# Stationary float32 weights in the second layer, and the order of a state-space mixer's turns, on eight cores of a Trainium2

## The chip, the cores and the metric

The kernel runs on the 8 NeuronCores of one Trainium2 chip. Each core computes the 64 output frames of one chunk; nothing is exchanged between cores. A core has five engines with queues of their own: PE (TensorE, matmuls; PEld is its weight load), DVE (VectorE), ACT (ScalarE), POOL (GpSimd) and SP, which here only issues DMAs. The metric is the device time in microseconds (us) of the slowest core.

## The reference

Two layers over 16 meta tokens and 512 frames, width 1024. Layer 0 is a diagonal complex state-space mixer (S5) with a GLU and a gated FFN; layer 1 is sliding-window attention on keys and values projected once, and another FFN. Cut to what the change touches:

```python
D_MODEL, CHUNK, N_HEADS, HEAD_DIM, FFN_DIM, CONV_WIDTH = 1024, 64, 16, 64, 2816, 3
def s5_mixer(u, ...):                       # layer 0
    bu = einsum('blgh,gph->blgp', ug, b_bar)                   # input maps
    _, states = associative_scan(_ssm_combine, (a, bu), axis=1)
    y = einsum('blgp,ghp->blgh', states, c).real + d_skip * u
    g = gelu(y); val, gate = split(g @ w_glu, 2); return val * sigmoid(gate)
def window_sink_attention(hn, k, v, w_q, sinks, w_o):          # layer 1
    q = hn @ w_q                            # 1024 x 1024, float32
    ...                                     # softmax over 3 chunks of keys and a sink
    return o @ w_o                          # 1024 x 1024, float32
def conv_ffn(h, w_up, conv_w, w_down):
    up = h @ w_up                           # 1024 x 5632, float32
    up = causal_depthwise_conv(up, conv_w)  # width 3: a frame needs its 2 predecessors
    gate, val = split(up, 2)
    return (silu(gate) * val) @ w_down      # 2816 x 1024
# each layer: h = h + mixer(rms_norm(h)); h = h + conv_ffn(rms_norm(h)); at the end a final rms_norm
```

## The kernel before

Channels lie on the 128 partitions (KD = 8 tiles of 128), tokens along the row. The engines' programs are written out by hand, each in its own block; semaphores order them, so the place of an instruction in its engine's program is the order in which it runs.

**The mixer.** The 32 pairs of groups go in NB = 8 blocks. For a block, DVE forms input maps (`in_map`), PE turns them by 12 transposes (`input_map`, L890; two parts, of 8 and 4), ACT copies them out of PSUM (`map_copy`, L623), PE makes the sums that enter the recurrence (`additions`, L903, 32 matmuls), DVE turns and scans them (`states`, L1416 to L1430), PE makes a small kernel (`kernels`, L917 to L924), which goes through DRAM and comes back as Toeplitz tiles, and PE makes the outputs two turns later (`outputs`, L939 and L945). A loop over turns on PE and one on ACT fix the order; DVE alternates `in_map(b + 2)` and `states(b)`. `additions(b)` waits for ACT's copy of all three planes of block b's map and for DVE to have read the sums of b - 1; `states(b)` waits for `additions(b)`. After the last block follow transposes (L959), gelu and the GLU's matmuls (L992, L993), then FFN 0 and the keys and values.

**Layer 1** needs 64 own tokens and 2 past ones for the convolution: NQ = 66. Queries, output projection and the six pieces of the up projection (five of 512 + 512 columns, one of 256 + 256) are plain float32. Their weights arrive in tiles of 1 MB (`big`), 18 of them in rotation, and are the moving operand: `packed_own` (L1060) holds 64 own tokens stationary on half the columns of the array, gates on one half and values on the other, 512 weights moving; `packed_past` (L1068) repeats the pass for the past tokens with 32 stationary columns on each quarter and 256 moving. So results have tokens on partitions, and what needs channels on partitions is turned back by transposes (`turned`, L1075 and L1077): the queries once, the residual stream once, each piece of the up projection once, one piece late. The scale of the RMS norm is one number for a partition there. The residual enters the output projection's sum by 16 matmuls with an identity (`residual_rows`). ACT and DVE scale each piece out of PSUM, wait for the transposes and copy again, then do the convolution (ACT the first tap, DVE two), silu and the product. The down projection (L1256) takes the result as stationary.

In the records a float32 matmul shows as two weight loads and two matmuls, a float32 transpose as one of each.

Of the kernel before, what the change touches and what calls it, by code (L numbers as in the profile page):

```python
# [21 lines left out]
ALU = mybir.AluOpType  # L22
# [17 lines left out]
NB = 8  # L40
# [65 lines left out]
ROWS = P // 4  # L106
# [43 lines left out]
def trunk(nc, par_small, par_keep, par_s5, consts, uraw, h0, dist_in, fin_gain, w_glu, w_up0, w_dn0, w_kv, w_q, w_o,  # L150
# [119 lines left out]
    qtok, qpast = z.put("qtok", D // 2), z.put("qpast", D // 4)  # L270
# [18 lines left out]
    h1, h1_past = z.put("h1", D // 2), z.put("h1_past", D // 4)  # L289
    fold2, fold4 = z.put("fold2", P), z.put("fold4", P)  # L290
# [3 lines left out]
    utok = [z.put(f"utok{n}", 512) for n in range(2)]  # L294
    upast = [z.put(f"upast{n}", 256) for n in range(2)]
# [5 lines left out]
    rq = [stat[:, n:n + 1] for n in (0, 1)]  # L301
    rv = [stat[:, n:n + 1] for n in (2, 3)]
    r1, ssq1 = stat[:, 4:6], stat[:, 6:8]
# [6 lines left out]
    with ctx:  # L310
# [38 lines left out]
        q_copied, qt_full, qt_copied, score_full, score_done, negm_ready, exp_done, p_ready = (  # L349
            sem(n) for n in ("q_copied", "qt_full", "qt_copied", "score_full", "score_done", "negm_ready",  # L350
                             "exp_done", "p_ready"))
        pt_full, pt_copied, ot_full, ot_copied, ssq1_done, r1_full, r1_read, r1_ready, x1_full, x1_done = (
            sem(n) for n in ("pt_full", "pt_copied", "ot_full", "ot_copied", "ssq1_done", "r1_full", "r1_read",
                             "r1_ready", "x1_full", "x1_done"))
        up_copied, past_copied, ut_full, tap1_done, conv1_done, silu1_done, actt_done = (
            sem(n) for n in ("up_copied", "past_copied", "ut_full", "tap1_done", "conv1_done", "silu1_done",
                             "actt_done"))
        sink_ready, past_scaled, fold_ready, h1_copied, h1_past_copied, own_back, past_back = (
            sem(n) for n in ("sink_ready", "past_scaled", "fold_ready", "h1_copied", "h1_past_copied",
                             "own_back", "past_back"))  # L360
# [29 lines left out]
        o1, o1_past = ps[:, 6, :], ps[:, 7, 0:256]  # L390
        up_ps = lambda j: ps[:, 6 * (j % 2), :]
        up_past = lambda j: ps[:, 6 * (j % 2) + 1, 0:256]
        turned_own = lambda bank, q, tiles: ps[:, bank, 0:tiles * P].rearrange("p (m q n) -> p q m n", m=tiles, q=2)[:, q]

        def turned_past(bank, q, tiles):

            per = tiles // 2
            return ps[:, bank, 0:per * P].rearrange("p (i g n) -> p g i n", i=per, g=4)[:, 2 * q:2 * q + 2, :, 0:PAST]

        def past_cols(o, q, tiles):  # L400

            per = tiles // 2
            return o[:, q, 0:tiles, 0:PAST].rearrange("p (g i) n -> p g i n", i=per)

        by_half = lambda o: o.rearrange("p (q m) n -> p q m n", q=2)
        y1 = ps[:, 3, :]
        r1_ps, ssqf_ps = ps[:, 5, 0:2], ps[:, 4, 0:1]
# [151 lines left out]
        def _(eng):  # L559
# [110 lines left out]
            for i in range(NB + LAG):  # L670
                if i == NB - 2:
                    kern_copy(NB - 1)
                if i + 1 < NB:
                    map_copy(i + 1, (0, 1))
                if i < NB - 2:
                    for b in kernels_in(i):
                        kern_copy(b)
                if i >= LAG:
                    y_copy(i - LAG)
                if i + 1 < NB:  # L680
                    map_copy(i + 1, (2,))
# [115 lines left out]
            eng.wait_ge(big_used, B_O)  # L797
            eng.wait_ge(col_read, 1)
            run(qtok[:, :], ps[:, 6, :], ACT.Copy, scale=rq[0]).then_inc(q_copied, 1)
            eng.wait_ge(qt_full, 1)  # L800
            for q in range(2):
                ins = run(by_half(qt)[:, q, :, PAST:NQ], turned_own(4, q, 4), ACT.Copy)
            ins.then_inc(qt_copied, 1)
# [9 lines left out]
            eng.wait_ge(big_used, B_UP)  # L813
            run(h1[:, :], o1, ACT.Copy).then_inc(h1_copied, 1)
            eng.wait_ge(h1_copied, 1)
            run(junk[:, :], h1[:, :], ACT.Square, accum_out=ssq1[:, 0:1])
            eng.wait_ge(h1_past_copied, 1)
            run(osb[:, 0:256], h1_past[:, :], ACT.Square, accum_out=ssq1[:, 1:2]).then_inc(ssq1_done, 1)
            eng.wait_ge(r1_full, 1)
            run(r1, r1_ps, ACT.Sqrt, scale=1.0 / D, bias=eps[:, :]).then_inc(r1_read, 1)  # L820
            eng.wait_ge(r1_ready, 1)

            def piece_copy(j):
                eng.wait_ge(big_used, piece_end(j))
                if j >= 2:
                    eng.wait_ge(ut_full, j - 1)
                run(utok[j % 2][:, 0:FW[j]], up_ps(j)[:, 0:FW[j]], ACT.Copy, scale=r1[:, 0:1]).then_inc(up_copied, 1)

            def piece_taps(j):
                eng.wait_ge(ut_full, j + 1)  # L830
                n = FW[j] // P
                if j >= 1:
                    eng.wait_ge(conv1_done, 2 * j)
                run(u66[:, :, 0:n, PAST:NQ], ps[:, 4, 0:FW[j]].rearrange("p (m q n) -> p q m n", m=n, q=2), ACT.Copy
                    ).then_inc(own_back, 1)
                eng.wait_ge(own_back, j + 1)
# [14 lines left out]
            for j in range(len(FW)):  # L851
                piece_copy(j)
                piece_taps(j)
                piece_silu(j)
# [10 lines left out]
        def _(pe):  # L865
# [98 lines left out]
            for i in range(NB + LAG):  # L964
                if SBB <= i < NB - 1:
                    additions(i)
                if i == NB - 2:
# [5 lines left out]
                if i < NB - 2:  # L973
                    for b in kernels_in(i):
                        kernels(b)
                if i >= LAG and i != NB - 1:
                    outputs(i - LAG)
                if i + 1 < NB:
                    input_map(i + 1, (2,))
# [77 lines left out]
            def packed_own(own, x, k, weights, width, start, stop):  # L1057

                for q in range(2):
                    ins = mm(own[q * CHUNK:(q + 1) * CHUNK, 0:width], x[:, k, PAST:NQ],  # L1060
                             weights[:, q * width:(q + 1) * width], start=start, stop=stop)
                return ins

            def packed_past(past, x, k, weights, width, start, stop):

                for g in range(4):
                    part = slice(g * width // 2, (g + 1) * width // 2)
                    ins = mm(past[g * ROWS:(g + 1) * ROWS, 0:width // 2], x[:, k, 0:ROWS], weights[:, part],  # L1068
                             start=start, stop=stop)
                return ins  # L1070

            def turned(bank, own, past_bank, past, tiles):

                for n in range(tiles):
                    tr(ps[:, bank, n * P:(n + 1) * P], own[:, n * P:(n + 1) * P], ident)  # L1075
                for i in range(tiles // 2):
                    ins = tr(ps[:, past_bank, i * P:(i + 1) * P], past[:, i * P:(i + 1) * P], ident)  # L1077
                return ins
# [4 lines left out]
            for k in range(KD):  # L1083
# [13 lines left out]
            at = Q0 - DN0  # L1097
            for q in range(2):
                mm(col_ps(0, slice(q * CHUNK, (q + 1) * CHUNK)), rinv[0:1, at + PAST:at + NQ], one, start=True, stop=True)
            for g in range(4):  # L1100
                mm(col_ps(1, slice(g * ROWS, (g + 1) * ROWS)), rinv[0:1, at:at + ROWS], one, start=True, stop=True)
# [19 lines left out]
            def query_transposes():  # L1121
                pe.wait_ge(q_copied, 1)
                pe.wait_ge(past_scaled, 1)
                pe.wait_ge(kt_done, 2)
                turned(4, qtok, 5, qpast, 4).then_inc(qt_full, 1)

            def scores(quad):
                pe.wait_ge(qt_copied, 2)
# [31 lines left out]
            def residual_rows():  # L1160

                for k in range(4):
                    for c in range(2):
                        mm(o1[c * CHUNK:(c + 1) * CHUNK, k * P:(k + 1) * P], h[:, 4 * c + k, Q0 + PAST:WTOK], ident,
                           start=k == 0, stop=False)
                for i in range(2):
# [675 lines left out]
```

## Time and profile before

| | |
|---|---|
| Median of 3 runs | 467.8 us (465.84 to 469.42) |
| Profiled execution | 464.68 us, span of its slowest core 462.9 us |
| Spans of the cores | 460.8 to 462.9 us |
| PE busy | 414.4 us of 462.9 |
| DVE, ACT busy | 319.8 us, 244.6 us |
| Mean granted TensorE clock of the cores | 0.959 to 0.972 |
| HBM read | 97.40 MB |

PE's busy time is the union of its records. A record's length contains the way through the array, so two that follow each other overlap: the rate of a stream is read from the spacing of starts, not from the mean length. The stages on the slowest core: mixer from 41 to 103 us, GLU to 143, FFN 0 and keys to 322, queries to 333, attention and output projection to 371, up projection from 372.7 to 436.7, down projection to 457.

### The profile page before, as it was taken

What the parts mean: (1) busy time and instruction counts of PE and PEld (TensorE: products, weight loads), DVE (VectorE), ACT (ScalarE), POOL (GpSimd) and SP (SyncE); (2) the same over time, 40 slices, a digit from 0 to 9 for tenths busy, and PEclk for the clock granted to TensorE, in tenths of its full rate; (3) what the DMA queues carried; (4) which work ended last, traced back from release to release, by engine and by line L of the source; (5) the groups of instructions that cost most, each with busy time, mean ns of one, the idle gap of its engine ahead of it and who ended that gap; (6) DMA issues with size and microseconds to landing.
All of it is one profiled execution on the core that took longest, in us unless ns stands there. A gap on an engine that the chain in (4) does not pass through costs nothing.

```text
span 462.9 us, 10478 instructions; the slowest of 8 cores (460.8 to 462.9 us)
## 1 busy us (share of the span) xinstructions
PE 414.4 (90%) x4209; PEld 328.0 (71%) x4209; DVE 319.8 (69%) x699; ACT 244.6 (53%) x480; POOL 23.5 (5%) x25
## 2 busy tenths in 40 slices
PE   0835798989996999999999999999978989999995
PEld 0614677779996999999999999998564434444531
DVE  6997899878886799999999957665057213333421
ACT  1595232369656587888888756564035124333320
POOL 2002254200000000000000000000000000000000
PEclk9975999999999799999999999999995999999999
DMA  8910464439984179889897798768819999999200
GB/s 203 335 60 1 92 125 95 94 61 282 353 259 151 50 222 306 261 259 308 253 296 229 237 297 253 220 222 253 299 52 309 341 346 312 318 348 344 110 1 23
DMA packets 30684, 99.32 MB, mean 215 GB/s; under 512 B 3563, under 2 KB 13101, under 8 KB 25261
## 3 DMA queue, kind: packets, MB, share of 16 engines
q1 hardware_dynamic: 29117, 96.07, 67.8%
q10 hardware_dynamic: 1520, 2.58, 1.7%
q8 instruction: 34, 0.56, 0.5%
q14 instruction: 13, 0.11, 0.1%
HBM read 97.40 MB, written 1.25 MB: 213 GB/s over the span
## 4 chain that ended last, share of the span: by engine, by line
PE 85%; DVE 6%; ACT 6%; issue 2%; DMA 1%; ACTq 0%
PE ps L992 30%; PE ps L993 14%; PE ps L1060 12%; PE ps L1068 6%; PE ps L1256 4%; PE ps L903 4%; PE ps L890 3%; PE ps L945 2%; PE ps L917 1%; ACT win L623 1%; PE ps L1075 1%; PE ps L939 1%; PE ps L1031 1%; PE ps L1145 1%; PE ps L1157 1%
## 5 line engine op out<-in xcount | busy, mean ns | idle before, releaser
L1464 DVE TENSOR_TENSOR w_lo<-raw,w_hi 128x1024 fp32r<-128x1024 f32 (+1 forms) x88 | 105.0, 1197 | 24.4 <-ACT w_hi L666 24.1
L992 PE MATMUL ps<-xu,w_hi 128*128 128x424 f32 x352 | 109.6, 375 | 3.4 <-DVE xu L1513 3.4
L666 ACT ACTIVATE w_hi<-raw 128x1024 fp32r<-128x1024 f32 (+1 forms) x88 | 90.9, 1036 | 27.6 <-PE ps L993 27.3
L993 PE MATMUL ps<-xu,w_lo 128*128 128x212 f32 x352 | 92.4, 262 | 0.0
L992 PEld LDWEIGHTS ps<-xu,w_hi 128*128 128x128 f32 x352 | 67.5, 192 | 5.6 <-issue 3.7
L993 PEld LDWEIGHTS ps<-xu,w_lo 128*128 128x128 f32 x352 | 68.4, 194 | 0.0
L992 PE MATMUL ps<-act,w_hi 128*128 128x420 f32 x176 | 53.2, 368 | 0.0
L993 PE MATMUL ps<-act,w_lo 128*128 128x210 f32 x176 | 45.5, 259 | 0.0
L992 PE MATMUL ps<-xg,w_hi 128*128 128x432 f32 x128 | 39.7, 373 | 0.0
L993 PEld LDWEIGHTS ps<-act,w_lo 128*128 128x128 f32 x176 | 33.6, 191 | 0.0
L992 PEld LDWEIGHTS ps<-act,w_hi 128*128 128x128 f32 x176 | 33.0, 188 | 0.5
L993 PE MATMUL ps<-xg,w_lo 128*128 128x216 f32 x128 | 33.4, 261 | 0.0
L890 PE MATMUL ps<-cst,win_t 128*128 128x128 f32 x96 | 16.2, 312 | 16.0 <-ACT win L623 9.7
L890 PEld LDWEIGHTS ps<-cst,win_t 128*128 128x128 f32 x96 | 11.9, 158 | 19.6 <-ACT win L623 6.8
L1693 DVE SCALAR_TENSOR_TENSOR cv<-u,keep,cv 128x64 f32<-128x64 f32 x88 | 18.8, 280 | 9.1 <-ACT cv L842 8.7
L992 PEld LDWEIGHTS ps<-xg,w_hi 128*128 128x128 f32 x128 | 24.0, 188 | 1.3
L993 PEld LDWEIGHTS ps<-xg,w_lo 128*128 128x128 f32 x128 | 24.4, 191 | 0.0
L1743 POOL TENSOR_TENSOR cpow<-lam,c 128x512 f32<-128x512 f32 x18 | 20.0, 1140 | 44.9 <-DVE cpow L1402 23.0
L872 PE MATMUL ps<-usq,cst 128*128 128x272 f32 x32 | 10.6, 508 | 12.9 <-ACT usq L570 12.9
L623 ACT ACTIVATE win<-ps 128x512 f32<-128x512 f32 x24 | 13.5, 596 | 15.6 <-PE ps L890 15.0
L903 PE MATMUL ps<-u,win 128*64 128x67 f32 x512 | 18.2, 234 | 2.7 <-ACT win L623 2.7
L903 PEld LDWEIGHTS ps<-u,win 128*64 128x64 f32 x512 | 17.1, 147 | 4.5 <-ACT win L623 3.7
(314 smaller groups left out, 691.2 us busy)
## 6 DMA issues: line engine op xcount, KB each, us to landing
raw<-w_up SPq DMA_DIRECT2D x44, 512.0 KB, 5.6
raw<-w_glu SPq DMA_DIRECT2D x16, 512.0 KB, 10.6
raw<-w_dn SPq DMA_DIRECT2D x16, 448.0 KB, 5.3
big_act<-w_up SPq DMA_DIRECT2D x7, 1024.0 KB, 12.2
big<-w_up SPq DMA_DIRECT2D x6, 1024.0 KB, 18.6
big_raw<-w_up SPq DMA_DIRECT2D x5, 1024.0 KB, 13.7
big<-w_dn SPq DMA_DIRECT2D x5, 1024.0 KB, 15.7
toep<-kern_scratch SPq DMA_DIRECT2D x64, 64.0 KB, 2.8
```

The source lines that it names most:

```text
L623: run(win[:, b % NWB, n].rearrange("p q s -> p (q s)"), map_ps[n], ACT.Copy).then_inc(map_copied, 1)
L666: run(w_hi[:, s % NSPL, 0:n], raw_of(s), ACT.Copy).then_inc(hi_done, 1)
L890: ins = tr(map_ps[n][:, q * P:(q + 1) * P], win_t[:, b % 2, n, q].rearrange("p t h -> p (t h)"), ident)
L903: ins = mm(flat[t * S:(t + 1) * S, v_cols(r * PB + q)], win[:, b % NWB, n, q, t * S:(t + 1) * S], u5[:, 2 * (PB * b + q) + t, 0:NV], start ...
L992: mm(acc_of(a, 2 * n), hi, x[:, k, :, :].rearrange("p e n -> p (e n)"), start=start, stop=False)
L993: return mm(acc_of(a, n), lo, x[:, k, 0, 0:n], start=False, stop=stop)
L1060: ins = mm(own[q * CHUNK:(q + 1) * CHUNK, 0:width], x[:, k, PAST:NQ], weights[:, q * width:(q + 1) * width], start=start, stop=stop)
L1068: ins = mm(past[g * ROWS:(g + 1) * ROWS, 0:width // 2], x[:, k, 0:ROWS], weights[:, part], start=start, stop=stop)
L1256: ins = mm(y1[c * CHUNK:(c + 1) * CHUNK, :], actt[:, k, :], big[n % len(big)][:, at:at + 512], start=False, stop=k == KF - 1)
L1464: tt(w_lo[:, s % NSPL, n], raw_of(s)[:, n], f32(w_hi[:, s % NSPL, n]), ALU.subtract).then_inc(lo_done, 1)
L1693: ins = stt(c, u66[:, q, n, t:t + CHUNK], cw[:, 1, t, m:m + 1], c, ALU.mult, ALU.add)
L1743: ins = tt(cpow[:, b % NCP, n], powers(b, part, 1), terms(c0, b, part), ALU.mult)
```

## The change

Two edits that don't touch each other.

1. In the mixer's loops, on PE: the sums (`additions`) stand first in each turn from turn 1 on (before: from turn 4 on), the second part of the next block's input maps stands ahead of the outputs rather than behind them, and the last kernel stands behind the first part of the maps as in every other turn. On ACT the copy of that second part stands ahead of the copy of the outputs.
2. In layer 1 the operands change places: `by_weights` holds a 128 x 128 float32 block of weights stationary and moves all 66 tokens, 8 matmuls for each k where there were 2 + 4. Channels come out on partitions. The transposes, the residual's matmuls and the copies back go; DVE scales the queries and each piece straight out of PSUM by a row of the inverse norms, adds the residual itself, and the sum of squares is taken by 8 matmuls with a matrix of ones. The first entry of the residual into the down projection becomes 8 matmuls.

```diff
             for i in range(NB + LAG):
-                if SBB <= i < NB - 1:
+                if 1 <= i < NB - 1:
                     additions(i)
-                if i == NB - 2:
-                    kernels(NB - 1)
                 if i + 1 < NB:
                     input_map(i + 1, (0, 1))
-                if i < SBB:
+                if i == 0:
                     additions(i)
-                if i < NB - 2:
-                    for b in kernels_in(i):
-                        kernels(b)
+                for b in kernels_in(i):
+                    kernels(b)
+                if i + 1 < NB:
+                    input_map(i + 1, (2,))
                 if i >= LAG and i != NB - 1:
                     outputs(i - LAG)
-                if i + 1 < NB:
-                    input_map(i + 1, (2,))
...
+            def by_weights(bank, x, k, weights, width, start, stop):
+
+                tiles = width // P
                 for q in range(2):
...
+                    for n in (range(tiles)[::-1] if stop else range(tiles)):
+                        at = q * width + n * P
+                        ins = mm(ps[:, bank + q, n * NQ:(n + 1) * NQ], weights[:, at:at + P], x[:, k, :],
+                                 start=start and n == 0, stop=stop and n == 0)
                 return ins
...
-                packed_own(o1, xq, k, two_k(n, k), 512, k == 0, k == KD - 1)
-            for k in range(KD):
-                n = B_Q + k // 2
-                ins = packed_past(o1_past, xq, k, two_k(n, k), 512, k == 0, k == KD - 1)
+                ins = by_weights(Q_BANK, xq, k, two_k(n, k), 512, k == 0, k == KD - 1)
...
-            query_transposes()
-            residual_rows()
             scores(0)
...
-                    packed_own(up_ps(j), x1f, k, weights(k), w, k == 0, k == KD - 1)
-                    if k == 1:
-                        between()
-                for k in range(KD):
-                    ins = packed_past(up_past(j), x1f, k, weights(k), w, k == 0, k == KD - 1)
+                    ins = by_weights(up_bank1(j), x1f, k, weights(k), w, k == 0, k == KD - 1)
                     if k % per == per - 1:
                         ins.then_inc(big_used, 1)
+                    if j == 0 and k == 3:
+                        first_scales()
...
+                for k in range(KD):
+                    ins = mm(r1_ps, ones[:, :], sqx[:, k, :], start=k == 0, stop=k == KD - 1)
...
             dve.wait_ge(big_used, B_UP)
...
             for q in range(2):
...
+                four = slice(4 * q, 4 * q + 4)
+                tt(h1[:, four, :], tiles_ps(O_BANK + q, 4), h[:, four, Q0:WTOK], ALU.add).then_inc(h1_ready, 1)
+                dve.wait_ge(h1_ready, q + 1)
+                tt(x1f[:, four, :], h1[:, four, :], gain(G_FFN1)[:, four, None].to_broadcast([P, 4, NQ]), ALU.mult
+                   ).then_inc(x1_done, 1)
...
+                    ins = tt(u66[:, q, 0:n, :], tiles_ps(up_bank1(j) + q, n), r1[:, None, :].to_broadcast([P, n, NQ]),
+                             ALU.mult)
```

The first place is PE's program in the mixer, one turn from one block of sums to the next (`u_91`, `win`: sums; `cst,win_t`: map transposes; `cpow`, `c_89`, `skip`: kernel; `toep`, `zst`: outputs). Before, turn 5:

```order
L903 MATMUL ps<-u_91,win 64x67 x32
L890 MATMUL ps<-cst,win_t 128x128 x8
L917 MATMUL ps<-cpow,bpad 32x112 x12
L921 MATMUL ps<-c_89,bpad 32x16 x8
L924 MATMUL ps<-skip,cst 32x16 x4
L939 MATMUL ps<-toep,u_91 32x128 x8
L945 MATMUL ps<-cpow,zst 32x128 x32
L890 MATMUL ps<-cst,win_t 128x128 x4
```

Of the change:

```order
L855 MATMUL ps<-u_91,win 64x67 x32
L842 MATMUL ps<-cst,win_t 128x128 x8
L869 MATMUL ps<-cpow,bpad 32x112 x12
L873 MATMUL ps<-c_89,bpad 32x16 x8
L876 MATMUL ps<-skip,cst 32x16 x4
L842 MATMUL ps<-cst,win_t 128x128 x4
L891 MATMUL ps<-toep,u_91 32x128 x8
L897 MATMUL ps<-cpow,zst 32x128 x32
```

The last four transposes moved ahead of the outputs; the next sums follow the outputs directly.

The second place is PE's program where the output projection ends and the first piece of the up projection begins (`ot`: attention output, `x1f`: normed input, `big_...`: a tile of weights). Before:

```order
L1060 MATMUL ps<-big_raw_169,ot 64x512 x4
L1068 MATMUL ps<-big_raw_169,ot 32x256 x8
L1075 MATMUL ps<-cst,h_158 128x128 x4
```

```order
L1060 MATMUL ps<-big_raw_170,x1f 64x512 x4
L1231 MATMUL ps<-stat,fold_160 128x1
L1231 MATMUL ps<-stat,fold_161 128x1
L1060 MATMUL ps<-big_act_144,x1f 64x512 x4
```

Of the change:

```order
L1012 MATMUL ps<-ot,big_raw_163 128x66 x16
L1012 MATMUL ps<-x1f,big_raw_164 128x66 x16
L1012 MATMUL ps<-x1f,big_act_142 128x66 x16
L1132 MATMUL ps<-sqx,ones 128x66 x8
L1012 MATMUL ps<-x1f,big_act_143 128x66 x16
```

A tile of weights is now used by 16 matmuls of 128 x 66 in one place, where it was used by 4 of 64 x 512 and, later in the piece, 8 of 32 x 256; no transpose stands between the two projections.

## Rows read from the trace of the kernel before

**Rows 1.** The page, busy time of each engine, its share, and instructions.
```profile
PE 414.4 (90%) x4209; PEld 328.0 (71%) x4209; DVE 319.8 (69%) x699; ACT 244.6 (53%) x480; POOL 23.5 (5%) x25
```

**Rows 2.** Two windows: length, busy us of PE, PEld, DVE, ACT, POOL, clock, DMA share, GB/s.
```profile
350.00:360.00 10.00, 10.00 (x84) 5.14 (x86) 6.71 (x21) 5.13 (x22) 0.00 (x0) 0.65 0.98 305
400.00:410.00 10.00, 10.00 (x98) 4.28 (x96) 4.37 (x19) 2.19 (x8) 0.00 (x0) 1.00 1.01 350
```

**Rows 3.** Timeline of PE in the mixer: start, us, operation, records, idle and releaser.
```profile
50.67 1.06 PE L890 MATMUL ps<-cst,win_t 128*128 128x128 f32 x8 [0.93 <-ACT win L623]
...
79.05 2.09 PE L903 MATMUL ps<-u,win 128*64 128x67 f32 x64 [0.69 <-ACT win L623]
81.06 1.09 PE L890 MATMUL ps<-cst,win_t 128*128 128x128 f32 x8
82.08 0.78 PE L917 MATMUL ps<-cpow,bpad 128*32 128x112 f32 x24
...
84.77 0.66 PE L890 MATMUL ps<-cst,win_t 128*128 128x128 f32 x4
86.11 2.09 PE L903 MATMUL ps<-u,win 128*64 128x67 f32 x64 [0.69 <-ACT win L623]
...
93.32 2.09 PE L903 MATMUL ps<-u,win 128*64 128x67 f32 x64 [0.69 <-ACT win L623]
```

**Rows 4.** Timeline of DVE in the mixer: first step of three states, one input map.
```profile
74.11 0.72 DVE L1416 TENSOR_TENSOR zrot<-ps,phase 128x536 f32<-128x536 f32 x1 [0.27 <-PE ps L903]
...
78.73 1.75 DVE L1396 TENSOR_TENSOR win_t<-lam,bbar 128x1536 f32<-128x1536 f32 x1
81.18 0.72 DVE L1416 TENSOR_TENSOR zrot<-ps,phase 128x536 f32<-128x536 f32 x1 [0.70 <-PE ps L903]
...
95.46 0.72 DVE L1416 TENSOR_TENSOR zrot<-ps,phase 128x536 f32<-128x536 f32 x1 [2.50 <-PE ps L903]
```

**Rows 5.** Timeline of PE from the queries to the first scores.
```profile
322.31 7.09 PE L1060 MATMUL ps<-big,xq 128*64 128x512 f32 x32
...
332.92 0.28 PE L1099 MATMUL ps<-ones,rinv 1*64 1x1 f32 x4
...
333.29 0.53 PE L1103 MATMUL ps<-ones,rinv 1*128 1x1 f32 x4
...
336.68 0.60 PE L1075 MATMUL ps<-cst,qtok 128*128 128x128 f32 x4
...
339.03 0.93 PE L1134 MATMUL ps<-kt,qt 64*66 64x210 f32 x8
```

**Rows 6.** Timeline of PE: streams with 128 stationary columns and few moving.
```profile
319.65 0.27 PE L995 MATMUL ps<-xkv,w_hi 128*128 128x210 f32 x1
...
322.11 0.28 PE L996 MATMUL ps<-xkv,w_lo 128*128 128x210 f32 x1
...
362.99 0.69 PE L1145 MATMUL ps<-cst,prob 66*128 66x66 f32 x8
...
374.60 0.61 PE L1231 MATMUL ps<-stat,fold 128*128 128x1 f32 x4
```

**Rows 7.** Timeline of PE, second quarter of the output projection, and its end.
```profile
359.46 1.94 PE L1060 MATMUL ps<-big,ot 128*64 128x512 f32 x8
...
362.32 0.74 PE L1157 MATMUL ps<-pt,v 128*64 128x66 f32 x16
...
369.48 1.07 PE L1068 MATMUL ps<-big_raw,ot 128*32 128x256 f32 x16
...
372.73 1.94 PE L1060 MATMUL ps<-big_raw,x1f 128*64 128x512 f32 x8 [0.59 <-DVE x1f L1665]
```

**Rows 8.** Timeline of PE, end of the up projection and start of the down projection.
```profile
436.73 1.12 PE L1246 MATMUL ps<-h,cst 128*128 128x512 f32 x2
...
439.65 0.44 PE L1075 MATMUL ps<-cst,utok 128*128 128x128 f32 x2
...
440.13 1.94 PE L1256 MATMUL ps<-big_raw,actt 128*64 128x512 f32 x8
```

More of the change, by code:

```diff
@@ L288, in trunk @@
     z = Zone(Z_XA, KD * 2 * LOC)
-    h1, h1_past = z.put("h1", D // 2), z.put("h1_past", D // 4)
-    fold2, fold4 = z.put("fold2", P), z.put("fold4", P)
+    h1 = z.put("h1", KD * NQ)[:].rearrange("p (k n) -> p k n", k=KD)
+    fold2 = z.put("fold2", P)
     Z_PT = z.col
@@ L293, in trunk @@
     z = Zone(Z_PT, 2 * HEADS * NQ)
-    utok = [z.put(f"utok{n}", 512) for n in range(2)]
-    upast = [z.put(f"upast{n}", 256) for n in range(2)]
+    sqx = z.put("sqx", KD * NQ)[:].rearrange("p (k n) -> p k n", k=KD)
+    r1 = z.put("r1", NQ)
     fgain = z.put("fgain", D // 2)
@@ L386, in trunk @@
         stat_ps = lambda n: ps[:, 3, 0:n]
[L390 to L405, printed above, removed]
+        tiles_ps = lambda bank, n: ps[:, bank, 0:n * NQ].rearrange("p (i t) -> p i t", i=n)
+        Q_BANK, O_BANK = 6, 6
+        up_bank1 = lambda j: (0, 6)[j % 2]
         y1 = ps[:, 3, :]
-        r1_ps, ssqf_ps = ps[:, 5, 0:2], ps[:, 4, 0:1]
+        r1_ps, ssqf_ps = ps[:, 2, 0:NQ], ps[:, 4, 0:1]
         score_ps = lambda s: ps[0:NQ, s % 2, s % 4 // 2 * KEYS:(s % 4 // 2 + 1) * KEYS]
@@ L811, in _ @@
             pt_copy(3)
[L813 to L818, printed above, removed]
-            eng.wait_ge(r1_full, 1)
[L820 to L827, printed above, removed]
-            def piece_taps(j):
[L830 to L836, printed above, removed]
+            for q in range(2):
+                eng.wait_ge(h1_ready, q + 1)
+                run(sqx[:, 4 * q:4 * q + 4, :], h1[:, 4 * q:4 * q + 4, :], ACT.Square).then_inc(ssq1_done, 1)
+            eng.wait_ge(r1_full, 1)
+            run(r1[:, :], r1_ps, ACT.Sqrt, scale=1.0 / D, bias=eps[:, :]).then_inc(r1_read, 1)
+            def piece_taps(j):
+                eng.wait_ge(up_scaled, j + 1)
                 if j >= 1:
@@ L1201, in _, with piece @@
             output_projection(3)
-            pe.wait_ge(h1_copied, 1)
-            pe.wait_ge(h1_past_copied, 1)
-            turned(2, h1, 3, h1_past, 4).then_inc(x1_full, 1)
-            def piece(j, between):
+            def piece(j):
                 w = FW[j]
                 if j >= 2:
-                    pe.wait_ge(up_copied, j - 1)
-                    pe.wait_ge(past_copied, j - 1)
+                    pe.wait_ge(up_scaled, j - 1)
                 per = BIG // (2 * w)
@@ L1591, in _ @@
             ins.then_inc(col_read, 1)
-            dve.wait_ge(col_read, 2)
-            ts(qpast[:, :], o1_past, rq[1], None, ALU.mult).then_inc(past_scaled, 1)
-            dve.wait_ge(qt_full, 1)
-            for q in range(2):
-                ins = copy(past_cols(by_half(qt), q, 4), turned_past(5, q, 4))
-            ins.then_inc(qt_copied, 1)
+            dve.wait_ge(col_read, 1)
             def values_scaled():
@@ L1652, in _ @@
             part = lambda t, a, n: t[:, None, a:a + n].to_broadcast([P, P // n, n])
[L1653 to L1654 removed]
+            tt(cut2(fold2, CHUNK), part(ident, 0, CHUNK), part(ident, CHUNK, CHUNK), ALU.add).then_inc(fold_ready, 1)
             outputs_copy(3)
             dve.wait_ge(big_used, B_UP)
[L1659 removed]
@@ L1687, in conv1 @@
+                ins.then_inc(up_scaled, 1)
             def conv1(j, q):
```

144 lines of the change are left out of this document (33 added, 111 removed).

## The prediction

> **What bounds the kernel now.** I read the busy time of the engines first: PE is busy 414.4 us of 462.9 [rows 1], more than any other. In the up projection it has no idle time at all: the window 400 to 410 shows PE busy 10.00 of 10.00 at the full clock of 2.4 GHz, with the DMA share at 1.01 and DVE and ACT below half [rows 2]. Two things could bound it there, so I read the timeline of PE: its records follow each other without a wait for a tile of weights, so the matmuls set the pace and the transfers just keep up. In the mixer the timeline shows a wait of 0.69 us ahead of each block of sums, ended by ACT's copy of the input maps [rows 3], and behind it DVE waiting 0.27, 0.70 and 2.50 us for those sums [rows 4]: there PE's order is on the path. The number that decides this case is the spacing of starts in a stream whose stationary operand has 128 float32 columns, and three streams of the trace give it [rows 6].
>
> **The change, part by part.**
>
> *Spacing.* After the change PE has one kind of work in the queries, the output and the up projection: load 128 float32 columns, move 66. The trace of before doesn't show this pair; its neighbours on both sides do. With 1 column moving, four records take 0.61 us, of which the last one's length is some 0.25: three steps of 0.12 [rows 6]. With 210 columns moving, the starts at 319.65 and 322.11 are 22 steps apart, 0.112 each [rows 6]. The moving side grew from 1 to 210 columns and the step didn't grow: the weight load sets it, at 0.112, and it runs beside the matmul before. 66 lies between 1 and 210, so I take 0.112, with 0.109 and 0.120 as ends.
> The Trainium skill (TensorE: Matmul & The Clock Gate, LDWEIGHTS) puts a load at columns / 1.2 ns, 107 ns for 128, whatever the rows; by that the sum would end 5 us lower. The trace agrees within 5% and shows the handover on top.
>
> *How many.* A float32 matmul is two records. Queries 8 x 8 = 64 matmuls, output the same, up 8 x 44 = 352, sum of squares 8: 488 matmuls, 976 records, 976 x 0.112 = 109.3 us. What they replace: queries 322.31 to 332.92, 10.6 us [rows 5]; output, four quarters of 359.46 to 362.32 = 2.86 us, 11.4 us [rows 7]; up projection with its transposes and first scales 372.73 to 436.73, 64.0 us [rows 7, 8]. Together 86.0. **Cost 23.3 us**, all on the path, since PE has no slack there.
> The old pass used its columns better: it loaded 64 or 32 columns for 512 or 256 moving and ran two or four such passes side by side. The Trainium skill (TensorEngine Tiling (Array Packing), When to Use Tiling) advises against this edit: where one side has 64 or fewer, it is to be the stationary one, with column tiling. At 66 tokens that is the shape of before; the sum above agrees with it, by rows.
>
> *What goes.* The small matmuls of the own and past scales, 332.92 to 333.29: 0.4 us. Query transposes and the residual's matmuls, 336.68 to 339.03: 2.4 us [rows 5]; DVE now scales the queries out of PSUM, two steps of 264 columns, hidden by the 3.4 us in which PE makes the first half of the values (333.29 to 336.68), so the scores come at once; without that cover it would cost about 1 us. The last piece's transposes in the down projection, 439.65 to 440.13: 0.5 us [rows 8]. Between output and up projection PE stood from 370.5 (369.48 + 1.07) to 372.73 [rows 7]: a copy, transposes, a scaling. Now DVE does two steps of 264 columns for the first half, each some 0.4 us (half of the 0.72 of 536 columns in [rows 4]), and with the handovers 1.1 us: 1.1 us less. Together **4.4 us gained**. The other half, the squares on ACT and the scales have until k = 3 of the first piece and later, 7 us behind. The residual in the down projection (8 matmuls for one, 1.1 us now [rows 8]) I cost at nothing; 16 records at 0.112 would be 0.7 more at most.
>
> *First quarter of the output projection.* It lies in a stretch whose granted clock is 0.65 on the mean, part at 1.2 GHz, which came after PE waited for the softmax [rows 2]. That wait stays. A stream that takes longer has more of itself there: 0.5 us, between 0 and 2.
>
> *Covers of the rest.* DVE and ACT per piece: their windows are under half full now [rows 2], the steps for a piece become fewer, and a piece grows from 11.6 to 128 x 0.112 = 14.3 us. DMA: a tile of 1 MB is needed every 3.6 us (32 records), where 350 GB/s bring one in 3.0 [rows 2]. And it is released when its 16 matmuls are done, where it waited for the second pass over the piece. So transfers fall back behind PE and give nothing.
>
> *The mixer.* From sums to sums a turn takes 86.11 - 79.05 = 7.06 us [rows 3]. Its work: 79.05 to 84.77 = 5.7, and four transposes, half of the eight's 1.02: 6.2. The rest is the copy of the last maps, which nothing covers. With the outputs (1.9 us) between those transposes and the next sums, it is covered, and the turn falls to 6.2. Count on from the second block of sums: they come where 50.67 has the maps, at 50.7; the turn without outputs takes 2.0 + 1.0 + 0.8 and the copies behind them, about 5.6; five turns of 6.2 follow; the last sums begin at 87.3 instead of 93.32: 6.0 earlier. Is DVE next? States take 78.73 - 74.11 = 4.6 and an input map 1.75 [rows 4], 6.35 a turn; from 53.3 on, the last states could begin at 88.0, while the last sums end at 87.3 + 2.1 = 89.4. So PE still sets it, by 1.4 us. On ACT the copy of the outputs stands 0.6 us later, and PE needs it a turn later. The last kernel's way through DRAM has three outputs' time. All that follows (outputs, gelu, GLU) hangs on the last states and moves with them. Upper end 6.0, lower end only the four waits of 0.69, 2.8; I take **5.4 gained**, since PE's stream has small stalls that I haven't modelled.
>
> **Sum:** 464.7 (the profiled execution) + 23.3 - 4.4 + 0.5 - 5.4 = 478.7 us. That execution stands 3.1 under the median of the three runs, so I put the forecast between: **480 us**.
>
> **Rivals.**
> 1. *The load runs at the transposes' rate: faster than before.* Eight transposes with 128 and 82 stationary columns and 66 moving take 0.69 us, some 0.067 a step [rows 6], so the array can be filled quicker than 0.112. If plain float32 were loaded so, 976 x 0.067 = 65 us, 21 less than before; transfers at 3.0 us a tile would then take back about 6, and the time is near 440. It decides from 0.098 on: (86.0 + 4.4 - 0.5 + 5.4) / 976. Against it: the rows with 1 and with 210 columns, which are no transposes. 3%.
> 2. *Load and matmul don't overlap.* Then a step is 0.112 and the 66 columns, together about 0.17, and the sum 57 us higher: 536. The Trainium skill (TensorE: Matmul & The Clock Gate, The mechanism) says so: a load overlaps with matmuls in flight only when the row group differs, and here it never does. Against it: 210 columns move within the step of 0.112. 3%.
> 3. *The granted clock falls in the stream,* as the array moves columns for only half of each step. At 1.2 GHz the step doubles: each 10 us of work cost 10 more, all of it 588, a fifth of it some 500. For it: the 0.65 of the window 350 to 360 [rows 2]. Against it: PE had idled ahead of that, and here it has no pause; the mixer's short matmuls keep the full clock. 4%.
> 4. *The new order in the mixer does nothing,* because another wait stands behind ACT's: a map not yet made by DVE, or the outputs waiting for a Toeplitz tile. Then 485. For it: DVE would be only 1.4 us from the path. 6%.
> 5. *Everything small goes well:* step 0.104, mixer 6.0, and the difference is within the noise, 468 to 472. 2%.
>
> **The numbers.** The forecast's own case has 82%. Its bounds: step 0.109 to 0.120 is -3 to +8, the mixer -0.6 to +2.6, the first quarter -0.5 to +1.5, executions differ by some 3. Range 472 to 490, which takes in rival 4 and leaves out 1, 2, most of 3. About 1% is what a measurement of this kernel can tell from no change. Faster by more than 1%: rival 1, 0.03. Within 1%: rival 5 and a little, 0.03. Slower: 0.94.
>
> **What would show it.** The stream of 128 x 66 in steps of 0.112, PE's window full at clock 1.00; up projection 80 us; queries to first scores 1 us longer than the 16.7 of before; 1.1 us between output and up projection; in the mixer no wait for ACT ahead of the sums, turns of 6.2 to 6.4 us, the last states 5 to 6 us earlier. Wrong if the step lies elsewhere than 0.109 to 0.120, if PE waits for tiles of weights, or if DVE's turn comes out longer than PE's.

## The result: 22% slower, in the clock

| | before | changed |
|---|---|---|
| Median | 469.49 us of 6 (465.84 to 486.98) | 582.57 us of 6 (572.88 to 593.09) |
| Ratio | | 1.225, 95% interval 1.219 to 1.231 |
| Profiled execution | 464.68 us | 573.31 us |
| Spans of the cores | 460.8 to 462.9 us | 549.7 to 571.4 us |
| Mean granted clock of the cores | 0.959 to 0.972 | 0.803 to 0.832 |

In part of the executions of every kernel the cores of a die run slower; the ratios leave these out, so some medians below lie above their profiles, and the profiled 573.31 us of the changed kernel lies with its undisturbed ones (572.88 and 573.79).

Two rows of the page of the changed kernel: the busy times, to be held against [rows 1], and the granted clock in 40 slices of 14.3 us, in tenths:

```profile
PE 521.7 (91%) x4338; PEld 487.8 (85%) x4338; DVE 319.8 (56%) x688; ACT 235.1 (41%) x462; POOL 23.5 (4%) x25
...
PEclk9959999999799999999999997555555555555589
```

PE's busy time grew by 107 us for 129 records more; DVE's did not. The windows of the slowest core, with the columns of [rows 2]:

```profile
330.00:340.00 10.00, 10.00 (x90) 9.92 (x90) 0.90 (x4) 0.00 (x0) 0.00 (x0) 1.00 0.62 216
350.00:360.00 10.00, 8.73 (x59) 7.56 (x59) 8.24 (x22) 6.56 (x29) 0.00 (x0) 0.50 1.00 300
400.00:410.00 10.00, 10.00 (x49) 10.00 (x49) 0.57 (x1) 0.32 (x1) 0.00 (x0) 0.50 0.48 182
530.00:540.00 10.00, 10.00 (x49) 10.00 (x48) 4.60 (x19) 2.45 (x9) 0.00 (x0) 0.50 0.01 2
550.00:560.00 10.00, 10.00 (x48) 3.21 (x46) 0.00 (x0) 0.00 (x0) 0.00 (x0) 1.00 0.00 0
```

At 330 the queries run 90 records in 10 us at 2.4 GHz. From about 349 on the clock is 0.50, 1.2 GHz, and in the up projection PE, busy for all of the window, makes 49. It gets 2.4 GHz back at about 547, in the down projection. On the timeline of PE:

```profile
323.78 1.46 PE L1012 MATMUL ps<-xq,big 128*128 128x66 f32 x12
...
338.13 0.52 PE L1031 MATMUL ps<-ones,rinv 1*128 1x1 f32 x4
...
347.73 0.93 PE L1058 MATMUL ps<-kt,qt 64*66 64x210 f32 x8 [1.32 <-DVE prob L1503]
350.52 1.14 PE L1069 MATMUL ps<-cst,prob 66*128 66x66 f32 x8 [1.86 <-DVE prob L1519]
352.41 1.20 PE L1081 MATMUL ps<-pt,v 128*64 128x66 f32 x16 [0.75 <-ACT pt L770]
...
356.08 7.04 PE L1012 MATMUL ps<-ot,big 128*128 128x66 f32 x32
...
390.79 7.09 PE L1012 MATMUL ps<-x1f,big_raw 128*128 128x66 f32 x32 [0.99 <-DVE x1f L1553]
...
462.53 41.17 PE L1012 MATMUL ps<-x1f,big 128*128 128x66 f32 x192
503.49 20.69 PE L1012 MATMUL ps<-x1f,big_raw 128*128 128x66 f32 x96
...
544.59 1.97 PE L1140 MATMUL ps<-cst,h 128*64 128x128 f32 x16
```

The queries take 338.13 - 323.78 = 14.35 us for 128 records, 0.112 each. In the softmax PE waits three times, 1.32, 1.86 and 0.75 us. Behind it the same pair takes (503.49 - 462.53) / 192 = 0.213. Output and up projection with the sum of squares have 848 records; 848 x (0.213 - 0.112) = 86 us.

Cores 5 and 6 show more: they got the clock back for 20.5 us and lost it again. Core 5:

```profile
357.09 3.73 PE L1012 MATMUL ps<-ot,big 128*128 128x66 f32 x32
```

```profile
356.00:357.00 1.00, 1.00 (x9) 0.82 (x8) 0.70 (x3) 0.13 (x2) 0.00 (x0) 0.50 0.87 262
357.00:358.00 1.00, 1.00 (x12) 1.00 (x10) 0.97 (x3) 0.66 (x2) 0.00 (x0) 0.98 0.99 303
...
360.00:370.00 10.00, 10.00 (x117) 9.72 (x116) 2.37 (x7) 2.34 (x10) 0.00 (x0) 1.00 1.00 320
370.00:380.00 10.00, 8.62 (x76) 8.28 (x74) 1.94 (x5) 2.13 (x3) 0.00 (x0) 0.88 0.99 385
380.00:390.00 10.00, 10.00 (x49) 10.00 (x48) 0.00 (x0) 0.00 (x0) 0.00 (x0) 0.50 0.79 320
```

The clock was back at 357.0, when the output projection began (357.09); on core 6 it was back at 351.2, where that began at 351.27. So the 66-column stream brought the clock back on none of the eight cores: it went on at the clock at which it began. The loss, at 377.5, lies 1.1 us behind the start of the up projection at 376.39; ahead of that start PE had waited 0.99 us, and 0.39 ahead of the last quarter of the output projection.

The Trainium skill (TensorE: Matmul & The Clock Gate, Part 1: The HAM clock gate) ties the clock to how busy PE has been and says that activity releases the throttle. The fall in the softmax, where PE waits three times, agrees. The up projection does not: from 390.79 to 547 us PE has no wait at all, is busy 10.00 of 10.00 in the windows above, and stays at 0.50. The measurement decides.

**The mixer** lost its waits for ACT ahead of the sums from 62.20 us on, and gained others. PE of the changed kernel, against [rows 3]:

```profile
62.20 1.62 PE L855 MATMUL ps<-u,win 128*64 128x67 f32 x48
64.32 0.69 PE L855 MATMUL ps<-u,win 128*64 128x67 f32 x16 [0.50 <-issue]
...
69.64 0.70 PE L897 MATMUL ps<-cpow,zst 64*32 64x128 f32 x30 [0.79 <-issue]
70.26 2.09 PE L855 MATMUL ps<-u,win 128*64 128x67 f32 x64
...
73.31 0.78 PE L869 MATMUL ps<-cpow,bpad 128*32 128x112 f32 x24
74.30 0.29 PE L873 MATMUL ps<-c,bpad 128*32 128x16 f32 x13 [0.21 <-issue]
...
79.05 1.51 PE L855 MATMUL ps<-u,win 128*64 128x67 f32 x45 [1.18 <-issue]
...
93.20 0.51 PE L897 MATMUL ps<-cpow,zst 64*32 64x128 f32 x9 [1.28 <-issue]
93.64 2.09 PE L855 MATMUL ps<-u,win 128*64 128x67 f32 x64
...
101.31 0.65 PE L891 MATMUL ps<-toep,u 128*32 128x128 f32 x16 [0.79 <-DMA toep<-kern_scratch]
```

"issue" is a gap in which PE waits for nothing that the profile shows. The last sums begin at 93.64, where [rows 3] has 93.32. The gaps are regular: from 69.64 to 74.30 lie 30 + 64 + 8 + 24 = 126 matmul records (the 8 are transposes of maps), and the other distances are 126, 127 or twice that; with its weight load each record is two instructions. From 60 to 100 us PE has 1,128 matmul records, and the page of that window shows nine packets of one queue:

```profile
q8 instruction: 9, 0.15, 1.4%
```

1,128 / 9 = 125. In the trace the six gaps from 64.32 to 93.20 end 2.3 to 2.8 us after a packet of that queue begins. So I read the gaps as PE waiting for its next block of some 256 instructions.

### The profile page after: what moved, and what is told of

Same layout as the page of the kernel before. It is cut to its first block, busy times and chain, and to the rows that moved or that the text cites. A ratio compares the mean times of both kernels' runs of the same rounds, so it can differ in the third digit from the quotient of the medians.

```text
span 571.4 us, 10677 instructions; the slowest of 8 cores (549.7 to 571.4 us)
## 1 busy us (share of the span) xinstructions
PE 521.7 (91%) x4338; PEld 487.8 (85%) x4338; DVE 319.8 (56%) x688; ACT 235.1 (41%) x462; POOL 23.5 (4%) x25
## 4 chain that ended last, share of the span: by engine, by line
PE 86%; DVE 5%; ACT 4%; issue 2%; DMA 2%; SPq 1%; ACTq 0%
PE ps L1012 34%; PE ps L941 24%; PE ps L942 11%; PE ps L1149 3%; PE ps L855 3%; PE ps L842 2%; PE ps L897 1%; PE ps L1081 1%; PE ps L1069 1%; PE ps L869 1%; SPq L494 1%; ACT win L602 1%; DMA toep<-kern_scratch 1%; DMA kern_scratch<-kern 1%; PE ps L980 1%
## 5 line engine op out<-in xcount | busy, mean ns | idle before, releaser
L1565 DVE TENSOR_TENSOR u<-ps,r 128x264 f32<-128x264 f32 (+1 forms) x12 | 4.4, 404 | 106.1 <-PE ps L1012 106.1
L795 ACT ACTIVATE cv<-u,keep 128x64 f32<-128x64 f32 x44 | 11.2, 336 | 119.6 <-DVE u L1565 119.6
L1012 PE MATMUL ps<-x1f,big_act 128*128 128x66 f32 x224 | 48.4, 421 | 0.0
L1012 PEld LDWEIGHTS ps<-x1f,big_act 128*128 128x128 f32 x224 | 48.1, 333 | 0.0
L1012 PE MATMUL ps<-x1f,big 128*128 128x66 f32 x192 | 41.2, 421 | 0.0
L1012 PEld LDWEIGHTS ps<-x1f,big 128*128 128x128 f32 x192 | 41.1, 333 | 0.0
L1012 PE MATMUL ps<-x1f,big_raw 128*128 128x66 f32 x160 | 34.8, 421 | 1.0 <-DVE x1f L1553 1.0
L1012 PEld LDWEIGHTS ps<-x1f,big_raw 128*128 128x128 f32 x160 | 34.4, 333 | 1.2 <-DVE x1f L1553 1.2
L1012 PE MATMUL ps<-x1f,big_spl 128*128 128x66 f32 x128 | 27.5, 421 | 0.0
```

The lines of the kernel that those rows point to most:

```text
L795: ins = run(cv[q][:, n * CHUNK:(n + 1) * CHUNK], u66[:, q, n, PAST:NQ], ACT.Copy, scale=cw[:, 1, PAST, m:m + 1])
L1012: ins = mm(ps[:, bank + q, n * NQ:(n + 1) * NQ], weights[:, at:at + P], x[:, k, :], start=start and n == 0, stop=stop and n == 0)
```

## Experiments

**1. The mixer's order alone**, on the kernel before:

```diff
-                if SBB <= i < NB - 1:
+                if 1 <= i < NB - 1:
```

and the other edits of part 1.

> The kernel before with the new order in the mixer alone. Theory A (PE's instruction supply eats the gain): the gaps that the trace puts down to issue lie 256 PE records apart and end 2.3 to 2.8 us after an instruction fetch begins; without the waits for ACT the supply has no time to catch up, so of the 6.0 us that the order frees most goes into such gaps: 462 to 468 us, ratio 0.985 to 1.002. Rival B (the forecast's reading): 5.4 us less, ratio 0.988, on every core alike. Rival C: the new order has part in the 100 us, which would show as a ratio over 1.05.

Measured: ratio 1.001 (0.998 to 1.005), profiled execution 467.98 us. The edit is worth nothing, which is the time that theory A gave. Over the eight cores, from 45 us to the start of GLU, means in us:

| | GLU starts | waits for ACT | issue | waits for a transfer |
|---|---|---|---|---|
| before | 103.2 | 6.5 | 0.6 | 0.1 |
| order alone | 103.7 | 2.8 | 2.7 | 1.1 |

3.7 us of waits went, 3.1 came back as gaps of issue and as waits for the Toeplitz tiles.

**2. Layer 1's operands alone**, on the kernel before: `by_weights` and all of part 2.

> The kernel before with the new operands in layer 1 alone. Theory A (the granted clock): all of the loss is here, 568 to 578 us, with the clock at 0.50 through the up projection and a step of 0.213 us. Rival B (the two edits act together): under 520.

Measured: median 575.59 us, ratio 1.228 (1.219 to 1.237); clock 0.50 from about 350 us for 194 to 198 us on seven cores, the eighth getting it back for some 20 us (355.1 to 375.6, its output projection beginning at 355.21). All of the loss is here.

**3. The same matmuls with 128 columns moving**, 62 of them padding:

```diff
-                        ins = mm(ps[:, bank + q, n * NQ:(n + 1) * NQ], weights[:, at:at + P], x[:, k, :],
+                        ins = mm(ps[:, bank + q, n * P:(n + 1) * P], weights[:, at:at + P], x[:, k, :],
```

with `x` 128 tokens wide; the 62 are older tokens or zeros.

> The changed kernel with 128 moving columns in place of 66 in the queries, output and up projection (the 62 others are older tokens or zeros and are not read); weight loads and instruction count stay. At full clock a load takes 0.107 us and 128 float32 columns in two passes the same, so the step stays near 0.112. Theory A (PE's array moves columns for too little of each step, so the full clock is not granted): the clock comes back to 1.00 after the softmax and the whole takes 470 to 488 us. Rival B (weight loads back to back, whatever moves, keep it down, or once it has fallen it stays): clock 0.50, step 0.213 or more, 570 to 590 us.

Measured: ratio 1.037 (1.027 to 1.047), profiled execution 483.86 us; every core has a clock of 0.962 to 0.970. The queries, and core 0 behind the softmax:

```profile
324.65 14.47 PE L1013 MATMUL ps<-xq,big 128*128 128x128 f32 x128
```

```profile
354.00:358.00 4.00, 4.00 (x26) 4.00 (x25) 3.38 (x9) 2.42 (x10) 0.00 (x0) 0.59 0.98 305
358.00:362.00 4.00, 4.00 (x51) 3.81 (x50) 1.56 (x4) 0.93 (x5) 0.00 (x0) 1.00 1.00 324
```

The queries take what 66 columns took at this clock, and the clock lost in the softmax is back by 358 us, some three microseconds into the output projection, which begins at 354.37. On the other cores it is back between that start and 4 us behind it, and stays. Nearly twice the columns makes the kernel 89 us faster. The forecast's sum without the mixer's gain, 478.7 + 5.4 = 484.1, lies 0.2 us from this time.

**4. Each load as two of 64 columns**, on the two halves of the array:

```diff
+                        for c in (0, CHUNK):
+                            ins = mm(ps[c:c + CHUNK, bank + q, n * NQ:(n + 1) * NQ],
+                                     weights[:, at + c:at + c + CHUNK], x[:, k, :],
```

> The changed kernel with each block of 128 weight columns loaded as two of 64 on the two halves of the array, same 66 moving tokens, twice the matmuls. In the mixer's sums two such loads with 67 moving take 0.059 us a pair where a full load takes 0.112. Theory A (loads on different halves run side by side, and both halves moving keep the clock): clock 1.00 after the softmax, step of a pair 0.059 to 0.065, the up projection then waits for the DMAs, the end comes about 3.0 us a tile behind the transfers: 440 to 462 us, less than both kernels. Rival B (the loads share one path in this use, or the clock stays down): a pair of halves takes 0.112 at full clock or 0.21 at 1.2 GHz, 478 or 570 us and more. Rival C (the instruction supply, 256 records per fetch, becomes the bound): fetches back to back, some 3.7 us for 256 records, up projection 41 us or more with issue gaps.

Measured: ratio 1.012 (1.003 to 1.021), profiled execution 473.77 us. The queries and a stretch of the up projection:

```profile
323.55 7.53 PE L1013 MATMUL ps<-xq,big 128*64 128x66 f32 x245
333.57 0.64 PE L1013 MATMUL ps<-xq,big 128*64 128x66 f32 x11 [2.49 <-issue]
...
380.78 4.60 PE L1013 MATMUL ps<-x1f,big_act 128*64 128x66 f32 x128 [0.32 <-issue]
387.80 0.98 PE L1013 MATMUL ps<-x1f,big_act 128*64 128x66 f32 x22 [2.42 <-issue]
...
395.36 5.89 PE L1013 MATMUL ps<-x1f,big_spl 128*64 128x66 f32 x128 [2.97 <-issue]
402.87 3.17 PE L1013 MATMUL ps<-x1f,big_spl 128*64 128x66 f32 x86 [1.61 <-issue]
```

A pair of half loads costs about 7.3 / 122 = 0.060, half of the 0.112 of one full load, so loads on the two halves run side by side. But twice the records are issued, and each 128 of them meet a gap, some 7 us apart, while the transfers of the weights fill the DMA (share 1.00). From 370 to 445 us these gaps add up to 12 to 21 us on the eight cores, in kind what rival C expected, though a block takes nearer 7 us than its 3.7. The gain in the array goes to them and, on the two slowest cores, to a clock of 0.81 (last section): cores 0 and 1 have spans of 470.2 and 472.0 us, the others 460.4 to 467.5. It is the fastest form of the new operands, and not faster than before.

It also says something on the clock. With 66 columns moving behind each half load all eight cores got the clock back within 4 us of the output projection's start (core 4: start at 351.30, clock 1.00 from 353.8 on; cores 0 and 1 only to 0.81), though most lost it again for a few microseconds later. So 66 moving columns alone do not keep the clock at 0.50; behind full loads of 128 columns they never brought it back.

**5. The queries four times over**, for a long 66-column stream that starts at 2.4 GHz:

```diff
-            for k in range(KD):
+            for again, k in [(r, k) for r in range(4) for k in range(KD)]:
```

> The changed kernel with its first stream, the queries, issued four times over (512 records of 128x128 float32 loads with 66 moving columns instead of 128; the sums are those of the last pass, so nothing else changes). In the changed kernel the one pass ran from 323.8 to 338.1 us, .112 us a record, at a granted clock of 1.00, and the clock fell to .50 only in the softmax pause behind it. Theory A: such a stream does not hold the clock by itself: the four passes start at 1.00 and .112 a record, the clock falls inside them with no pause on PE, and the rest of them goes at .213 a record: between 57 us (it never falls) and 95 us (it falls at the end of the first pass and nothing else happens: 14.3 + 384 x .213 = 96), I expect 80 to 92 us. Theory B, the rival: the pause alone takes the clock away, and the stream that runs at full clock keeps it: 57.4 us for the four passes, .112 throughout, clock 1.00 until the scores.

Measured: one execution, 620.59 us. Core 1 (each core alike):

```profile
322.89 57.29 PE L1012 MATMUL ps<-xq,big 128*128 128x66 f32 x512
```

```profile
370.00:380.00 10.00, 10.00 (x92) 10.00 (x90) 0.00 (x0) 0.00 (x0) 0.00 (x0) 1.00 0.01 2
```

57.3 us, 0.112 a record, clock 1.00 to the end; then the softmax, and 0.50. Theory B holds for the stream, and I had expected A: such a stream *keeps* the clock that it has.

**6. 128 columns in the output projection alone.**

```diff
+            def by_weights(bank, x, k, weights, width, start, stop, lead=P - NQ):
...
+                        ins = mm(ps[:, bank + q, n * P + lead:(n + 1) * P], weights[:, at:at + P], x[:, k, lead:P],
...
+                ins = by_weights(O_BANK, ot, k, two_k(n, k), 512, k == 0, k == KD - 1, lead=0)
```

> The changed kernel with 128 moving columns (62 of them zeros) in the output projection alone; queries and up projection have 66. Everything on TensorE then has the spacing it has with 66 columns at the same clock, so only the clock can differ. In the kernel with 128 columns throughout the clock came back at 354 to 359 us on the cores looked at and stayed, through the two short waits ahead of the up projection (.39 and .99 us); in the changed kernel two cores got it back in the output projection and lost it behind the same two waits. Theory A, that the 66-column stream keeps a clock that it has (the queries four times over took 57.3 us at 1.00) but gives it up at a short pause and does not get it back at .50: the clock is back at about 358 us on all eight cores; at the up projection's start it is either lost on the cores where the pause falls badly (those end as in the changed kernel less some 20 us, 530 to 555 us) or kept (475 to 485 us); I expect most cores to lose it. Theory B, that output projection and pause decide nothing and the up projection alone loses it, somewhere in the stream and not at its start: all cores fall, at varied times later than 10 us into it. Theory C, the clock has nothing to do with the output projection's columns: 549 to 571 us as in the changed kernel.

Measured: one execution, 557.12 us. Spans of the cores and their mean clock:

```profile
core 0: 552.4 us, clock 0.831
core 1: 480.5 us, clock 0.964
```

All eight get the clock back in the output projection, 2.1 to 3.4 us behind its start, and all eight have the same two waits, of 0.39 us ahead of its last quarter and of 0.99 us behind it. Core 4, and core 1:

```profile
375.04 4.92 PE L1013 MATMUL ps<-x1f,big_raw 128*128 128x66 f32 x32 [0.99 <-DVE x1f L1555]
```

```profile
374.00:376.00 2.00, 1.01 (x10) 0.96 (x9) 1.64 (x4) 1.05 (x3) 0.00 (x0) 1.00 0.98 332
376.00:378.00 2.00, 2.00 (x18) 2.00 (x18) 0.00 (x0) 1.09 (x1) 0.00 (x0) 0.86 1.05 369
378.00:380.00 2.00, 2.00 (x12) 2.00 (x11) 0.00 (x0) 0.00 (x0) 0.00 (x0) 0.50 0.99 332
```

```profile
374.51 3.79 PE L1013 MATMUL ps<-x1f,big_raw 128*128 128x66 f32 x32 [0.99 <-DVE x1f L1555]
...
455.05 1.09 PE L1142 MATMUL ps<-cst,h 128*64 128x128 f32 x16
```

Seven cores lost the clock 2.0 to 2.6 us behind the start of the up projection. Core 1 did not, and it ran the whole of it, 720 records of 66 columns, in 455.05 - 374.51 = 80.5 us at 2.4 GHz. In one execution the same program takes 480 us on one core and 549 to 555 on the others, decided in those few microseconds. That is theory A, with its "most cores". That the waits are what takes the clock is inferred: where such a stream has no wait ahead of it (experiment 5) no core lost it, but no run has this up projection without them.

**7. 128 columns in the first piece of the up projection too**: the last edit, and

```diff
+                    ins = by_weights(up_bank1(j), x1f, k, weights(k), w, k == 0, k == KD - 1, lead=0 if j == 0 else P - NQ)
```

> The same, and 128 moving columns also in the first of the six pieces of the up projection (128 of 704 records); the other 576 records have 66. The two short waits at its start then lie between 128-column streams, as in the kernel with 128 columns throughout, which kept its clock there. Theory A: the 66-column stream starts at full clock, has no pause inside it, and keeps it to the end: span 478 to 484 us, median 484 to 496 us, as with 128 columns throughout, granted clock of a core over .95. Theory B, that it is the 66 moving columns as such which lose the clock in a stream this long (64 us, against the 57 us measured): the clock falls inside the stream, each 10 us of it after that cost 10 more: 500 to 550 us.

Measured: 486.7 us, ratio 1.040 (1.034 to 1.046), spans 477.8 to 483.8 us. Core 0 (each core alike):

```profile
370.00:380.00 10.00, 8.62 (x83) 8.29 (x80) 1.94 (x5) 2.13 (x3) 0.00 (x0) 1.00 1.01 337
...
440.00:450.00 10.00, 10.00 (x92) 10.00 (x91) 1.39 (x4) 0.09 (x1) 0.00 (x0) 1.00 0.00 0
```

576 of the 704 records still move 66 columns; with 128 columns on both sides of the two waits all eight cores keep the clock. 256 padded records give back 573.3 - 485.6 = 88 us of the profiled execution. What stays, 485.6 - 464.7 = 20.9 us, is near the 23.3 - 4.4 = 18.9 that the sum had for the spacing less what goes.

**8. Fewer PE records in the mixer**, on the kernel of experiment 1: three of four second matmuls of the sums left out, 48 records a turn.

```diff
-                        for n in (0, 2 - r):
+                        for n in (0, 2 - r) if q == 0 else (0,):
```

> The kernel before with the mixer's new order, and three of four of the second matmuls of each sum pair left out in every turn (48 PE records a turn fewer, about .35 us of array time; the mixed values are therefore not the reference's). Theory A, that the new order's gain is taken by PE's instruction supply (gaps that end for no wait, one every 256 records of PE): fewer records mean fewer such gaps, and each ends earlier: the gated unit starts 3 to 6 us earlier than with the new order alone (101.4 to 105.7 us on the eight cores), and the idle time put down to issue in the mixer falls from 2.1 to 4.8 us to under 2. Theory B, that the turn is bound by array time or by the chain between PE, DVE and ACT: seven turns of .35 us, at most 2.5 us earlier, and the same as in the kernel with fewer map transposes.

**9. Less array time, the records kept**: one of four quarters of the map transposes left out, 6 records a turn.

```diff
-                    for q in range(PB):
+                    for q in range(1 if b >= 2 else 0, PB):
```

> The kernel before with the mixer's new order, and one of four quarters of the map transposes left out in every turn from the third on (6 PE records a turn fewer, about .33 us of array time; the mixed values are therefore not the reference's). Theory A, instruction supply: array time as in the kernel with fewer sums, but an eighth of the records, so the gaps at every 256th record stay (2 to 5 us in the mixer) and the gated unit starts 0 to 1.5 us earlier than with the new order alone (101.4 to 105.7 us on the eight cores). Theory B, array time or the chain: as much earlier as the kernel with fewer sums, 1 to 2.5 us.

Profiled executions: 465.24 us (8) and 465.2 us (9). Means of the eight cores, one execution each, in us:

| | GLU starts | waits for ACT | issue | waits for a transfer |
|---|---|---|---|---|
| order alone (1) | 103.7 | 2.8 | 2.7 | 1.1 |
| fewer sums (8) | 100.1 | 2.8 | 2.6 | 2.4 |
| fewer transposes (9) | 101.7 | 2.9 | 3.1 | 1.1 |

With about equal array time left out (0.35 and 0.33 us a turn, as estimated ahead of the runs), fewer records gave 3.5 us and fewer transposes 1.9. The first lies where the theory of the supply has it, the second where its rival has it, and the gaps did not fall under 2 us. That records cost more than their array time is likely (though the cores of one kernel differ by up to 4.7 us); that the supply alone bounds the turn is not shown.

## Why the prediction was wrong

- **Spacing, right.** 0.112 at 2.4 GHz in the queries, in experiments 3 and 5 and on core 1 of experiment 6. The count was right as well: that core's up projection takes 80.5 us, forecast 80. Rival 2, load and matmul one behind the other, is out: 66 and 128 moving columns take the same 0.112.
- **The full clock for all of it, wrong: the step that failed.** The window at clock 1.00 was asked for only in "what would show it"; in the sum it was assumed. Rival 3 named the mechanism, with 588 us if all of the work were at 1.2 GHz, and got 4% on the argument that PE "had idled ahead of that, and here it has no pause". But the pause ahead of the output projection stayed, as the prediction itself wrote of its first quarter ("That wait stays"), so the stream *begins* at 1.2 GHz. Rival 3 had the fall inside the stream; it came ahead of it, in the softmax. The question was not whether the stream keeps the clock (experiment 5: it does) but what brings it back. Before, the clock was back at 357.0 on the slowest core, in the passes of 512 and 256 moving columns:

```profile
353.65 3.58 PE L1060 MATMUL ps<-big,ot 128*64 128x512 f32 x8
```

```profile
356.00:357.00 1.00, 1.00 (x4) 0.00 (x0) 0.70 (x1) 1.00 (x5) 0.00 (x0) 0.50 0.92 279
357.00:358.00 1.00, 1.00 (x18) 0.42 (x16) 0.00 (x0) 0.41 (x3) 0.00 (x0) 1.00 0.87 262
```

The new stream brought it back on no core. 484.1 + 86 us for the 848 records, and an estimated 3 for the rest of the attention and the start of the down projection at half rate, is the 573.3 measured.

- **First quarter of the output projection, 0.5 (0 to 2), wrong for the same reason:** 7.0 us against 3.7 at full clock. With 128 columns it took 5.2 against 3.8 (core 0 of experiment 3), inside that range.
- **The small things, right:** from the queries' start to the first scores 17.8 us where 16.7 stood, forecast 1 us longer; 1.0 us between output and up projection, forecast 1.1; the residual's 16 records 0.93 us at full clock (core 1 of experiment 6: 455.05 to 455.98) against 1.1.
- **DVE, ACT and DMA, right:** no wait for a tile of weights; at 400 us the DMA share had fallen to 0.48.
- **The mixer, -5.4, wrong: it gave nothing.** The waits for ACT did go, as forecast. "Small stalls that I haven't modelled" were what decided: 2.1 us more of issue and 1.0 of the Toeplitz tiles, the latter named in rival 4. That rival's 6% was too little: the trace of before had such gaps in the mixer on four of the eight cores, 1.1 us of them on the slowest, and they were not carried into the sum.
- **The advice of the Trainium skill, borne out.** The Trainium skill (TensorEngine Tiling (Array Packing), When to Use Tiling) speaks against these operands. Here they cost 4% at equal clock (experiments 3 and 7), and as they stand in the change they also left PE at the lower clock.

## To carry to other kernels

Ahead of every long stream ask at which clock it begins and whether it is of a kind that has been seen to bring the clock back; that a stream keeps 2.4 GHz says nothing about that. Where it isn't, a short stretch of fuller matmuls behind the last wait is cheap: padding 256 of 976 records gave back 88 of the 109 us here. And take a gain from fewer waits on an engine with hundreds of short instructions only up to the gaps of issue that its own trace already shows, on all cores.

## What the runs showed of the hardware

- **One stream, two clocks.** 128-column float32 loads with 66 columns moving ran 57 and 80 us at 2.4 GHz, and 156 us without a wait at 1.2 GHz (390.79 to 547). With 128 moving PE was back at 2.4 GHz at most 4 us after the output projection began, on all eight cores of experiments 3, 6 and 7. Behind waits of 0.39 and 0.99 us it lost the clock on seven of eight cores where 66 columns followed (experiment 6), on none of sixteen where 128 did (3 and 7). What the chip compares, and why core 1 escaped, stays open.
- **Loads on two halves of the array run side by side:** a pair of 64-column loads 0.060 us, one of 128 columns 0.112.
- **PE's instructions come in blocks** of about 127 matmul records with their loads; beside full weight transfers a block takes some 7 us (experiment 4), in the mixer some 4.8 ((93.20 - 64.32) / 6).
- **A third level of the clock.** In experiment 4 core 1 has 0.81 from 400 to 410 us:

```profile
400.00:410.00 10.00, 5.97 (x164) 5.67 (x163) 4.31 (x19) 2.43 (x9) 0.00 (x0) 0.81 1.00 353
```

The Trainium skill (TensorE: Matmul & The Clock Gate, Part 1: The HAM clock gate, Seeing it yourself) tells of a limiter that takes a whole die to 13/16, 0.8125, once three of its cores run dense matmuls. The level agrees, the whole die does not: from 401 to 404 us cores 0 and 1 are at 0.81 while cores 2 and 3 of the same die are at 1.00. The measurement decides.
